# Diffusion block on eight cores: the first norm's scale rows over TensorE, norms applied behind the matmuls

### What is the reference?

```python
h = modulate(rmsnorm(x, norm_mix[0]), sh1, sc1)          # sh, sc, g: six vectors of silu(c) @ ada_w[i] + ada_b[i]
h_c = modulate(rmsnorm(ctx, norm_mix[0]), mc[0], mc[1])  # the same with silu(c_ctx)
# attention: 8 heads, low-rank queries (256) and keys/values (128 + 64 rotary), 1024 + 256 keys
q = rmsnorm(h @ w_dq, q_norm) @ w_uq
kv_a = concat(h_c, h) @ w_dkv
kv = rmsnorm(kv_a[..., :128], kv_norm) @ w_ukv
p = softmax((q_nope @ k_nope.T + rope(q) @ rope(k).T) * ATTN_SCALE)
x = x + g1 * ((p @ v) @ w_o)
x = x + g2 * swiglu(modulate(rmsnorm(x, norm_ffn[0]), sh2, sc2), w_gate, w_up, w_down)   # 1024 -> 2816 -> 1024
# layer 1: b, c, v = split(h @ w_in, 3); y = (b * conv3(c * v)) @ w_out; then the same kind of swiglu
out = rmsnorm(x, final_norm)
```

### Which lines change?

- The four units of the first scale vector are transposed on TensorE and multiplied by both conditions there (`turned_unit`, `rows`, `columns`); the four shift units stay row products, now all on VectorE. One row of the condition is loaded instead of a copy for each partition, and spread over TensorE.
- The tokens' squares are summed in halves on VectorE and over TensorE; `kvt` is scaled on ScalarE, and its bias added later.
- Probabilities go to the transposes undivided; the values are divided by the sum and turned back (`values_turned`).
- Behind the attention `h` holds only `x` times the scale vector, with one more column that holds the shift. The inverse deviation is multiplied into the results of the matmuls, and the shift's result is added there. Squares are summed on VectorE, so that the norm needs two matmuls.
- Memory map: seven slots ahead of the attention's end and four behind it, instead of three and seven. Fewer of the late units lie ahead of the attention's tiles.

```diff
-SLOTS_X, SLOTS_K = 3, 7
+SLOTS_X, SLOTS_K = 7, 4
...
-        sp.dma_start(cs[:], cond).then_inc(in_cond, 16)
-        for u in range(2):
-            ada_in(u)
+        sp.dma_start(c_row[0:1, :, :], cond[0:1, :, :]).then_inc(in_cond, 16)
+        sp.dma_start(const[:], consts).then_inc(in_const, 16)
+        ada_in(0)
         sp.dma_start(vecs[:], vec).then_inc(in_vec, 16)
-        sp.dma_start(const[:], consts).then_inc(in_const, 16)
-        for u in range(2, 4):
-            ada_in(u)
+        sp.dma_start(dkv[:], w_dkv).then_inc(in_dkv, 16)
+        ada_in(1)
         sp.dma_start(x[:], x_own).then_inc(in_xo, 16)
-        sp.dma_start(dkv[:], w_dkv).then_inc(in_dkv, 16)
-        x_in(0)
-        for u in range(4, ADA_EARLY):
-            ada_in(u)
-            if u == 5:
-                x_in(1)
-        for c in range(2, N_CHUNK):
+        ada_in(2)
+        ada_in(3)
+        for c in range(N_CHUNK - 1):
             x_in(c)
+            ada_in(EARLY + c)
+        sp.dma_start(dq_w[:], attn_w[:, 0:2 * D].rearrange("p (k n) -> p k n", k=KD)).then_inc(in_dq, 16)
+        x_in(N_CHUNK - 1)
         sp.dma_start(tab_q[:], rope_q).then_inc(in_tabq, 16)
+        sp.wait_ge(row_mm, EARLY)
+        sp.dma_start(uq_w[:], attn_w[:, 2 * D:6 * D]).then_inc(in_uq, 16)
         sp.dma_start(tab_k[:], rope_k).then_inc(in_tabk, 16)
-        sp.dma_start(aw[:], attn_w).then_inc(in_aw, 16)
-        for u in range(SLOTS_X):
-            chunks = -(-(u + 1) * UNIT // (2 * KD))
+        sp.dma_start(uv_w[:], attn_w[:, 6 * D:7 * D].rearrange("p (h n) -> p h n", h=HEADS)).then_inc(in_uv, 16)
+        for u, chunks in enumerate((2, 3, 5)):
             sp.wait_ge(kv_mm, 2 * chunks)
             sp.wait_ge(tok_ss, chunks)
             w_in(u)
-        sp.wait_ge(ot_mm, HEADS)
+        sp.wait_ge(q_mm, Q_ABS + HEADS)
+        for u in range(3, SLOTS_X):
+            w_in(u)
+        sp.wait_ge(pv_mm, TILES)
...
+        def strip_sum(norm):
+            pe.wait_ge(sum_set, (KD - 2) * (norm - N_FFN0 + 1))
+            mm(ps[:, STAT, 0:STRIP], ones, sq_sum[:], start=True, stop=False)
+            pe.wait_ge(sq_set, 2 + KD * (norm - N_FFN0 + 1))
+            mm(ps[:, STAT, 0:STRIP], ones, sq[:, KD - 1, :], start=False, stop=True).then_inc(ss_mm, 1)
+        def turned_unit(u):
+            pe.wait_ge(in_ada[u], 16)
+            for b in range(4):
+                if u >= 1:
+                    pe.wait_ge(turn_d if b % 2 else turn_a, 2 * (u - 1) + b // 2 + 1)
+                for k in range(2):
+                    for half in range(2):
+                        at = (2 * k + half) * P
+                        last = nc.tensor.transpose(ps[:, b, at:at + P],
+                                                   ada_ring[:, u, half, (2 * b + k) * P:(2 * b + k + 1) * P], ident)
+                last.then_inc(turn_mm, 1)
+        def rows(u):
+            pe.wait_ge(turn_a, 2 * u + 2)
+            pe.wait_ge(turn_d, 2 * u + 2)
+            if u >= 2:
+                pe.wait_ge(col_set, u - 1)
             for k in range(KD):
-                last = mm(ps[:, 4 + n, 0:KVW], shb[n][:, k, :], dkv[:, k, :], start=k == 0, stop=k == KD - 1)
+                at = 32 * (k % 4)
+                last = mm(ps[at:at + 32, 4 + u % 2, 0:PAIR], c32[:, k, :], wt[:, u % 2, k, :], start=k < 4,
+                          stop=k >= 4, tile_position=(0, at))
+            last.then_inc(row_mm, 1)
...
+        def token_rows(c):
+            if c > 0:
+                pe.wait_ge(tok_sd, c)
+            pe.wait_ge(sq_add, c + 1)
+            for k in range(4):
+                last = mm(ps[32 * k:32 * k + 32, 7, 0:CHUNK], ones[:, 0:32], sqk[:, k, :], start=True, stop=True,
+                          tile_position=(0, 32 * k))
+            last.then_inc(tok_mm, 1)
+        def token_sums(c):
+            pe.wait_ge(tok_row_set, c + 1)
+            for n in range(2):
+                last = mm(ps[:, 7, CHUNK + n:CHUNK + n + 1], tok_row[:, n * P:(n + 1) * P], sel[:, 0:1], start=True,
+                          stop=True)
+            last.then_inc(tok_ss, 1)
+        def spread(n):
+            pe.wait_ge(diag_set, n + 1)
+            if n > 0:
+                pe.wait_ge(cs_set, n)
+            for k in range(KD):
+                last = mm(flat[:, (6 * 4 + k) * P:(6 * 4 + k + 1) * P], ones, diag[:, n, k, :], start=True, stop=True)
+            last.then_inc(cs_mm, 1)
+        pe.wait_ge(in_cond, 16)
+        pe.wait_ge(in_const, 16)
+        for k in range(KD):
+            for n in range(2):
+                last = mm(ps[:, 5, 2 * k + n:2 * k + n + 1], c_row[0:1, n, k * P:(k + 1) * P], ones[0:1, 0:1],
+                          start=True, stop=True)
+        last.then_inc(cond_mm, 1)
+        turned_unit(0)
+        spread(0)
+        rows(0)
+        columns(0)
+        turned_unit(1)
+        spread(1)
+        rows(1)
+        columns(1)
+        turned_unit(2)
+        pe.wait_ge(cs_set, 2)
+        norm_sum(N_QUERY, KD, 0)
+        rows(2)
+        columns(2)
+        turned_unit(3)
+        rows(3)
+        columns(3)
         pe.wait_ge(in_dkv, 16)
-        for c in range(N_CHUNK):
-            if c == N_CHUNK - 1:
-                pe.wait_ge(in_aw, 16)
-                pe.wait_ge(h_set, KD)
-                for m in range(QT):
-                    q_group(Q_DQ + m, [(dq_w[:, k, m * P:(m + 1) * P], h[:, k, :]) for k in range(KD)])
-            if c in (0, N_CHUNK - 1):
-                token_sums(c)
-            if c == N_CHUNK - 1:
-                bias_row(1)
+        for c in range(N_CHUNK - 1):
             compressed(2 * c)
-            if c == N_CHUNK - 1:
-                norm_sum(N_LORA, QT, 1)
+            token_rows(c)
             compressed(2 * c + 1)
-            if c == 1:
-                bias_row(0)
-            if 0 < c < N_CHUNK - 1:
-                token_sums(c)
+            token_sums(c)
+        pe.wait_ge(in_dq, 16)
+        pe.wait_ge(h_set, KD)
+        for m in range(QT):
+            q_group(Q_DQ + m, [(dq_w[:, k, m * P:(m + 1) * P], h[:, k, 0:STRIP]) for k in range(KD)])
+        bias_rows()
+        token_rows(N_CHUNK - 1)
+        compressed(KT - 2)
+        token_sums(N_CHUNK - 1)
+        bias_spread()
...
-            pe.wait_ge(p_set, i + 1)
+            pe.wait_ge(exp_set, i + 1)
...
+                last = mm(ps[0:rows, v_bank(i), 0:KVL], p_t[:, i % 2, t, 0:rows], kvt[:, t, 0:KVL], start=t == 0,
                           stop=t == KT - 1)
             last.then_inc(pv_mm, 1)
+        def values_turned(i):
+            rows = rows_of(i)
+            pe.wait_ge(pv_set, i + 1)
+            nc.tensor.transpose(ps[:, v_bank(i), 2 * P:2 * P + rows], o_tok[0:rows, i % 2, :],
+                                const[0:rows, 0, 0:rows]).then_inc(ov_mm, 1)
...
-        def ffn(norm, n, col, g, cols, hid_first, x_first):
+        def ffn(norm, first, past, cols, raw_first, hid_first, x_first):
             deviation(norm, D)
-            shift(n, col)
             for f in range(FT):
-                act.wait_ge(g_mm, g + 2 * f + 1)
+                act.wait_ge(raw_set, raw_first + f + 1)
                 if f >= 2:
                     act.wait_ge(hid_set, hid_first + f - 1)
-                nc.scalar.activation(gate_s[:, f % 2, 0:cols], ps[:, (g + 2 * f) % BANKS, 0:cols], ACT.Silu)\
-                    .then_inc(gate_set, 1)
+                nc.scalar.activation(gate_s[:, f % 2, 0:cols], gate_r[:, f % 2, first:first + cols], ACT.Silu,
+                                     bias=gate_r[:, f % 2, past:past + 1]).then_inc(gate_set, 1)
...
+            TT(sqk[:, 0:4, :], sqk[:, 0:4, :], sqk[:, 4:8, :], ALU.add).then_inc(sq_add, 1)
...
+        def shift_unit(c):
+            dve.wait_ge(in_ada[c], 32)
+            for half in range(2):
+                k = 2 * c + half
+                for n in range(2):
+                    m = 4 * c + 2 * half + n
+                    if m >= 2:
+                        dve.wait_ge(ada_e, m - 1)
+                    STT(out=spare[:, m % 2, :], in0=ada_ring[:, c, half, :], scalar=1.0, in1=cs[:, n, :],
+                        op0=ALU.mult, op1=ALU.mult, accum_out=sh_raw[:, k, n:n + 1]).then_inc(ada_e, 1)
...
-            nc.vector.tensor_scalar(probs[0:rows, i % 3, :], probs[0:rows, i % 3, :], rinv[0:rows, i:i + 1], None,
-                                    ALU.mult).then_inc(p_set, 1)
+            nc.vector.reciprocal(rinv[0:rows, i:i + 1], rsum[0:rows, i:i + 1]).then_inc(rinv_set, 1)
...
+            if n is not None:
+                dve.wait_ge(x_set, x_first + m + 1)
+                nc.vector.tensor_scalar(h[:, m, strip], x[:, m, strip], sv[:, n, m:m + 1], None, ALU.mult)\
+                    .then_inc(xs_set, 1)
+            if m >= 2:
+                done = x_first // KD * (KD - 2) + m - 2
+                dve.wait_ge(sq_set, 2 + x_first + m)
+                if m > 2:
+                    dve.wait_ge(sum_set, done)
```

(228 more changed lines are left out.)

447 lines of the change are left out of this document (206 added, 241 removed).

### What did one profiled run look like?

One profiled execution on the slowest core, in us unless ns is written; L12 is line 12 of the kernel. 1 busy time (PEld: TensorE's weight loads), 2 busy tenths in 40 slices (PEclk: granted clock), 3 DMA queues, 4 the chain that ended last, 5 costly groups with the idle time before them and its releaser, 6 DMA issues.

```text
span 556.0 us, 9367 instructions; the slowest of 8 cores (552.1 to 556.0 us)
## 1 busy us (share of the span) xinstructions
PE 468.6 (84%) x3558; PEld 440.7 (79%) x3558; DVE 260.1 (47%) x473; ACT 113.8 (20%) x272; POOL 65.4 (12%) x58
## 2 busy tenths in 40 slices
PE   0028587978989878799999999889998999999994
PEld 0028587945656478799999999889997999999994
DVE  1999986578989860512422310035555233000002
ACT  2355252323232322230000000120003100000001
POOL 1969103001101010000000000000000000000000
PEclk9986777969999976979999999979999999999998
DMA  7999729909576765999999999999999999999201
GB/s 231 331 331 323 264 104 310 335 19 297 167 266 196 274 203 165 311 345 338 343 342 340 343 339 329 342 337 340 340 338 338 346 342 337 337 340 341 102 1 38
DMA packets 18955, 153.78 MB, mean 277 GB/s; under 512 B 2016, under 2 KB 3424, under 8 KB 3936
## 3 DMA queue, kind: packets, MB, share of 16 engines
q1 hardware_dynamic: 13152, 111.25, 59.5%
q0 software_dynamic: 5760, 41.95, 22.4%
HBM read 152.66 MB, written 0.52 MB: 275 GB/s over the span
## 4 chain that ended last, share of the span: by engine, by line
PE 66%; DVE 14%; issue 12%; ACT 3%; DMA 3%; SPq 1%; DVEq 0%; ACTq 0%
PE ps L531 57%; DVE ada_ring L781 5%; DMA ada_ring<-ada 3%; DVE sacc L794 3%; PE ps L403 2%; DVE top L900 2%; PE ps L487 1%; PE ps L359 1%; PE ps L464 1%; DVE spare L768 1%; PE ps L393 1%; DVE rstd L799 1%; ACT probs L675 1%; ACT L610 1%; ACT sqk L590 1%
## 5 line engine op out<-in xcount | busy, mean ns | idle before, releaser
L531 PE MATMUL ps<-h,wk 128*128 128x130 f32 (+1 forms) x1260 | 147.2, 280 | 6.5 <-ACT h L617 6.5
L531 PEld LDWEIGHTS ps<-h,wk 128*128 128x128 f32 x1260 | 146.6, 196 | 6.9 <-issue 6.9
L781 DVE SCALAR_TENSOR_TENSOR ada_ring<-ada_ring,cs 128x1024 f32<-128x1024 f32 x80 | 93.9, 1219 | 3.6 <-DMA ada_ring<-ada 3.6
L944 DVE TENSOR_TENSOR hid<-gate_s,ps 128x130 f32<-128x130 f32 (+1 forms) x44 | 12.8, 290 | 123.7 <-PE ps L531 123.7
L531 PE MATMUL ps<-hid,wk 128*128 128x128 f32 (+1 forms) x588 | 66.4, 275 | 0.0
L531 PEld LDWEIGHTS ps<-hid,wk 128*128 128x128 f32 x588 | 66.0, 191 | 0.0
L531 PE MATMUL ps<-h,wx 128*128 128x128 f32 (+1 forms) x532 | 60.9, 276 | 3.9 <-ACT h L617 3.9
L531 PEld LDWEIGHTS ps<-h,wx 128*128 128x128 f32 x532 | 60.3, 192 | 4.1 <-issue 4.1
L1021 POOL DMA_DIRECT2D ada_ring<-ada x40 | 21.4, 535 | 317.4 <-DVE ada_ring L781 317.4
L935 DVE SCALAR_TENSOR_TENSOR x<-ps,mods,x 128x130 f32<-128x130 f32 (+1 forms) x32 | 11.2, 351 | 93.7 <-PE ps L531 93.5
L768 DVE SCALAR_TENSOR_TENSOR spare<-ada_ring,cs 128x1024 f32<-128x1024 f32 x19 | 46.3, 2500 | 10.1 <-DMA ada_ring<-ada 10.1
(11 more groups left out here) (107 smaller groups left out, 409.2 us busy)
## 6 DMA issues: line engine op xcount, KB each, us to landing
wk<-stream SPq DMA_DIRECT2D x42, 1408.0 KB, 34.7
ada_ring<-ada POOLq DMA_DIRECT2D x40, 1024.0 KB, 9.7
wx<-stream SPq DMA_DIRECT2D x20, 1408.0 KB, 36.5
ada_ring<-ada SPq DMA_DIRECT2D x8, 1024.0 KB, 11.4
xt<-x_all SPq DMA_DIRECT2D x5, 1024.0 KB, 13.9
aw<-attn_w SPq DMA_DIRECT2D x1, 3584.0 KB, 26.6
cs<-cond SPq DMA_DIRECT2D x1, 1024.0 KB, 6.6
dkv<-w_dkv SPq DMA_DIRECT2D x1, 768.0 KB, 20.5
```

Of the source, the lines that this page charges most:

```text
L531: last = mm(ps[:, g % BANKS, 0:cols], weight(), a, start=k == 0, stop=k == len(parts) - 1)
L781: STT(out=row, in0=row, scalar=1.0, in1=cs[:, 0, :], op0=ALU.mult, op1=ALU.mult, accum_out=mods[:, 2 * u + half:2 * u + half + 1]).then_in ...
L944: TT(hid[:, f, 0:cols], gate_s[:, f % 2, 0:cols], ps[:, (g + 2 * f + 1) % BANKS, 0:cols], ALU.mult)\
```

### How long did it take before?

| | |
|---|---|
| Median of 3 runs | 562.59 us (560.8 to 562.65) |
| Profiled execution, its time | 557.57 us |
| Its span, slowest core | 556.0 us |
| Spans of the 8 cores | 552.1 to 556.0 us |
| TensorE matmuls busy | 468.6 us (84%) |
| VectorE busy | 260.1 us (47%) |
| ScalarE busy | 113.8 us (20%) |
| GpSimd busy | 65.4 us (12%) |
| Moved by DMA | 153.78 MB, mean 277 GB/s |

### Faster or slower?

The kernel now needs 5.3% less time.

The changed kernel takes 0.9471 times the kernel before, 95% interval 0.9443 to 0.9499: 531.03 and 531.99 us, against a median of 561.69 us. Two of its four runs (548.99 and 550.24 us) had cores at a granted clock near 0.92; such runs are left out here and in the experiments, though they count in its plain median of 540.49 us. The forecast was 525 us, 508 to 542.

What follows compares the result with a forecast made beforehand. The prediction took VectorE as the limit before the queries and in the attention, and TensorE's weight streaming with norm stops in the last stages: 562.6 - 20 - 4 - 13 = 525.6 us; predicted 525 us, range 508 to 542.

Steps and rivals of the forecast that it cites:

- The last stages: Behind the attention: deviations applied behind the matmuls leave about 1 us of each 5.7 us norm stop; 13 us less.
- The forecast's own terms: Last stages: about 1 us of each 5.7 us norm gap stays, 1.5 us at the last norm, one more column returns 1.5.
- The early phase: Up to the attention: VectorE loses about 39 us of work, queries start near 65 to 70 us, attention near 101; 20 us less.
- The new chain: Early phase: transposes, condition rows and copies form a chain on TensorE while its clock is low; part of VectorE's saving not counted.
- The attention: Attention tiles: the 0.89 us probability scaling goes, TensorE's about 8.4 us of 9.1 becomes the limit; 0.6 us a tile, about 4 us.
- The way to be slower: Early chain starts attention 15 us later, VectorE stalls TensorE over 0.4 us in each of 44 pairs; 579 us, chance 0.03.

### Why was the prediction right, and where it missed?

The main cause of the gain is that TensorE no longer stops at the norms behind the attention, with enough weights loaded ahead to use that. With the three waits for the inverse deviation put back and all else kept, the kernel took 0.9682 times the time before, against 0.9471: 11.8 us of the 29.6 us gained. With three weight slots filled ahead instead of seven it took 546.19 and 546.86 us. The weight stages show that both are needed: they lasted 328.9 us in the changed kernel, 341.6 us with the waits put back, 348.1 us with three slots ahead, and 341.2 us before. So the two costs overlap and are not to be added.

The rest came ahead of the weight stages. On the slowest core of each kernel the attention started 8.7 us earlier and was 5.4 us shorter. The division alone is worth 4.5 us by a run. No run put the early work back: the products over TensorE, the halved squares and the new order of the loads are not told apart, and that VectorE's lighter load is what started the attention earlier is argued from the profiles.

- **The last stages, forecast 13 us less: right in size.** They measured 12.3 us less. The forecast's own terms (4.7 us at each of three norms, 1.5 at the last, less 1.5 for one more column) make 14.1, not 13, and it left out two things that pull against each other. Waits had also lowered TensorE's clock: before the change it was 0.79 and 0.78 behind the first two norms (1.00 behind the third), and with the waits put back 0.79 over 14.3 us after a wait of 3.2 us. And 6.9 us of new waits for weights took back much of that. The DMA engines were as busy before the change (share 0.99, 334 GB/s) as after (0.99, 329 GB/s), but TensorE never waited for weights then, and with its stops put back it doesn't either. The prediction took the weight stream as no limit. That the size came out right is in part luck.
- **The early phase, forecast 20 us less: the mis-sized term.** The attention started 8.7 us earlier. VectorE lost 39.4 us of work, as forecast (39 us), but the prediction expected the query projections at 65 to 70 us and they started at 79.9. The new chain that it named was not only work at a low clock: ScalarE squared the next chunk of tokens last in its queue, so that squares, addition, sums over TensorE and scaling ran one behind the other, 10.2 us a chunk. With the squares put earlier alone, a chunk took 6.4 us, the queries started at 70.4 us and the attention at 103.1, near the forecast's 101, and the kernel took 0.9257 times the time before, 12.0 us less than as changed. The low clock was an effect of this order: the same 16 matmuls took 4.48 us behind a gap and 2.7 to 2.8 us without one, and the clock was full from 45 to 70 us.
- **The attention, forecast 4 us less: near in size, its reason not borne out.** The prediction expected TensorE to become the limit, with 8.4 us of work and 0.6 us gained a tile. VectorE kept the pace and a tile became 0.97 us shorter (9.07 to 8.10 us); TensorE's work was about 8.0 us a tile (32.0 us busy over four tiles in the kernel with the division put back), so that it is now about level. Of the gain the stage kept 5.4 us: VectorE then waited 3.5 us for a modulation unit, which was issued late and shared the engines with four more weight slots. With the division alone put back the kernel took 4.5 us more and that wait was gone. It was gone too with the four slots issued behind the attention, and 1.3 us with the first four late loads issued earlier, where the kernel took 0.941 times the time before.
- **The way to be slower** (the early chain 15 us later, VectorE stalling TensorE behind each pair of groups) did not occur. The attention started earlier, and no wait of TensorE for VectorE is above 0.8 us in the weight stages.

The sum was 525 us and the kernel took 531 to 532 us, inside the range. The miss is that of the early phase, 8.7 us where 20 were counted, made smaller by 1.4 us too little forecast for the attention.

### What carries over to other kernels?

When an engine is relieved of most of its work, read what the next chunk waits for in the queues of the others: one ScalarE instruction placed last in the loop cost 12 us here. A wait taken off TensorE can be worth its length plus the low clock behind it, but only while the transfers are ahead; a faster stage needs a longer lead, so count its bytes against the measured GB/s. A gain can come back as a wait for transfers: eight tiles shorter by 0.97 us each brought 4.5 us at the end.

### What did the runs show of the hardware?

Gaps of TensorE of about 2 us were followed by a granted clock of 0.56, 0.67 and 0.66 (1.2 GHz for part of the stretch) in three early chunks in a row. TensorE was busy for 3.0 to 3.1 of the 5.1 to 5.2 us ahead of each; with the squares put earlier, without these gaps, the clock was 1.00 from 45 to 70 us.

Matmuls on separate groups of 32 columns ran beside each other. The 16 of one modulation unit, 379 ns and 256 columns each, stand in the chain of the changed kernel with 1.04 us, 65 ns each, where 16 ordinary ones of 192 columns took 2.71 us, 169 ns each, with the squares put earlier:

```profile
L401 PE MATMUL ps<-wt,c x64: 376/379/403, 17.0 to 35.4; 128*32 128x256 f32 x64
```

```profile
22.98 1.04 PE ps L401 x16
```

The Trainium skill describes this in "TensorE: Matmul & The Clock Gate", Measured speedup vs the span model, with 2.38 times for three column tiles. The trace agrees that column tiles overlap: fewer nanoseconds for more columns. The durations of the 16 add up to 6.1 us, but those of ordinary matmuls behind each other also add up to more than their time (275 ns each, 1024 of them in 114.36 us), so that sum is no measure of the packing. No run without it was made.

VectorE's row product took 2.50 us on average while GpSimd multiplied beside it and 1.22 us without; GpSimd's own products took 3.19 us in the first case, and 1.91 us for one of the same size, with other inputs, in the changed kernel.
